# The combination of a mixture of experts, moved from a block of its own into the block of the experts

**Trace summary.** One profiled execution on the slowest core, in us unless ns is written; L12 is line 12 of the kernel. 1 busy time (PEld: TensorE's weight loads), 2 busy tenths in 40 slices (PEclk: granted clock), 3 DMA queues, 4 the chain that ended last, 5 costly groups with the idle time before them and its releaser, 6 DMA issues. The chain is left out here.

```text
span 3543.9 us, 59895 instructions
## 1 busy us (share of the span) xinstructions
PE 3007.5 (85%) x26727; PEld 2046.0 (58%) x26727; DVE 1130.1 (32%) x1816; ACT 548.0 (15%) x994; POOL 214.4 (6%) x200
## 2 busy tenths in 40 slices
PE   7998588888787999996799999995797866887875
PEld 2544478888533444443799999984343634544442
DVE  4233578778442010336211111012203723100112
ACT  0001234333201000001100100100201611100001
POOL 1110111111100000000100000001000001000000
PEclk8997699999979999997799999997898987999997
DMA  8522321111405424722477777711211006999994
GB/s 313 182 103 89 85 60 53 53 53 29 162 1 122 136 71 113 268 82 106 166 281 253 254 263 276 259 69 60 97 48 66 1 0 255 425 428 427 426 427 177
DMA packets 242296, 596.96 MB, mean 168 GB/s; under 512 B 25717, under 2 KB 132759, under 8 KB 226553
## 3 DMA queue, kind: packets, MB, share of 16 engines
q1 hardware_dynamic: 210008, 488.85, 37.4%
q0 software_dynamic: 18400, 49.87, 4.9%
q10 hardware_dynamic: 13632, 54.40, 3.9%
HBM read 548.33 MB, written 44.73 MB: 167 GB/s over the span
## 5 line engine op out<-in xcount | busy, mean ns | idle before, releaser
L2712 PE MATMUL ps<-moe_xt,moe_wb 128*128 128x152 f32 (+1 forms) x3168 | 448.8, 303 | 1.7 <-DVE moe_xt L2893 1.1
L2712 PEld LDWEIGHTS ps<-moe_xt,moe_wb 128*128 128x128 f32 x3168 | 435.0, 191 | 11.3 <-issue 1.5
L1653 PE MATMUL ps<-ffn_h,ffn_wb 128*128 128x512 f32 x704 | 304.2, 595 | 17.8 <-PEq L1548 15.5
L2371 PE MATMUL ps<-hier_wb,hier_xt 128*64 128x256 f32 x2048 | 246.1, 396 | 74.0 <-DMA hier_wb<-in_expert_w_up 41.3
L2371 PEld LDWEIGHTS ps<-hier_wb,hier_xt 128*64 128x64 f32 x2048 | 162.5, 143 | 168.8 <-issue 66.8
L1653 PEld LDWEIGHTS ps<-ffn_h,ffn_wb 128*128 128x128 f32 x704 | 134.2, 191 | 187.8 <-issue 187.8
L867 PE MATMUL ps<-AT,X 64*64 64x64 f32 x4608 | 161.4, 227 | 34.2 <-DVE X L1159 30.1
L2719 PE MATMUL ps<-moe_hT,moe_wb 128*128 128x152 f32 x1408 | 187.6, 293 | 0.0
L2719 PEld LDWEIGHTS ps<-moe_hT,moe_wb 128*128 128x128 f32 x1408 | 183.3, 190 | 0.0
L867 PEld LDWEIGHTS ps<-AT,X 64*64 64x64 f32 x4608 | 152.0, 141 | 47.6 <-DVE X L1159 34.9
L1721 PE MATMUL ps<-ffn_g,ffn_wd 128*128 128x512 f32 x352 | 153.0, 598 | 3.0 <-PEq L1616 3.0
(11 more groups left out here) (494 smaller groups left out, 4008.5 us busy)
## 6 DMA issues: line engine op xcount, KB each, us to landing
moe_wb<-in_moe_w SPq DMA_DIRECT2D x54, 2048.0 KB, 10.3
hier_wb<-in_expert_w_gate SPq DMA_DIRECT2D x32, 2048.0 KB, 37.1
hier_wb<-in_expert_w_up SPq DMA_DIRECT2D x32, 2048.0 KB, 38.0
hier_wb<-in_expert_w_down SPq DMA_DIRECT2D x32, 2048.0 KB, 38.4
moe_wb<-in_moe_w SPq DMA_DIRECT2D x27, 1536.0 KB, 8.8
ada_late<-in_ada_w ACTq DMA_DIRECT2D x8, 3072.0 KB, 9.9
ffn_wb<-in_ffn_w SPq DMA_DIRECT2D x22, 1024.0 KB, 7.7
ada_rest<-in_ada_w POOLq DMA_DIRECT2D x64, 256.0 KB, 3.2
```

Of the source, the lines that this page charges most:

```text
L1653: mm = pe.matmul(k.ps[:, bank + q, :], wb[:, j, q, c, o * P:(o + 1) * P], h[:, c, :], start=c == 0, stop=c == KC - 1)
L2371: mm = pe.matmul(k.ps[both_halves(a), bank, 0:256], xs[:, c, :], wb[:, slot, at:at + 256], start=c == 0, stop=c == KC - 1)
L2712: mm = pe.matmul(k.ps[:, bank, 0:width], wb[:, slot, at:at + P], xs[:, c, :], start=c == 0, stop=c == KC - 1)
```

**Starting point.**

| what | us |
|---|---|
| device time, median of 3 (lowest to highest) | 3539.58 (3536.91 to 3546.32) |
| time of the profiled execution | 3545.75 |
| its span | 3543.9 |
| first expert block's first matmul with weights | 1724.88 |
| the further block's last result rows: first store issued | 2427.71 |
| `combine`: first gather issued | 2442.18 |
| `combine`: last addition to `x` begins (16 operations, 4.23 us) | 2468.63 |
| layer norm: first matmul | 2473.18 |

**Reference program.**

```python
DN_ALPHA = (2 * DEPTH) ** 0.25            # DEPTH = 2
# for each token: top-2 of 8 experts, softmax over the two logits gives w
# expert e:  y_e = (silu(h @ w1[e]) * (h @ w3[e])) @ w2[e]
# moe = w[0] * y_(first) + w[1] * y_(second)
# x = layer_norm(DN_ALPHA * x + gate * moe)
```

**Patch.** The four parts of `combine` become methods of a class, and the first expert stage calls them at the end of the programs of GpSimd, VectorE and TensorE in the experts' own block. The scaling of `x` moves to VectorE's program ahead of the first expert. The gathers wait on two semaphores: one that ScalarE raises when the stores of the eight experts have landed, and one that counts the stores of the further blocks (a block that is left out counts as stored). `yg` (16 KB of each partition) lives as long as the blocks. The second expert stage goes on calling `combine`, which does what it did.

```diff
+class Combine:
+    def gather(self, pool):
+        k, r = self.k, self.r
+        for q in range(NT):
+            pool.wait_ge(k.prod_v.sem, k.prod_v.at(q - 1))
+            for j in range(2):
+                pool.indirect_dma_start(
+                    out=self.yg[:, q % 2, j, :], out_offset=None, in_=r.out_d,
+                    in_offset=bass.IndirectOffsetOnAxis(ap=r.dest[:, 2 * q + j:2 * q + j + 1], axis=0)
+                ).then_inc(k.gathered[q % 2].sem, 16)
+
+    def scale_x(self, dve):
+        if self.alpha != 1.0:
+            dve.tensor_scalar(self.k.x[:, :, :], self.k.x[:, :, :], self.alpha, None, ALU.mult)
+            dve.drain()
...
@@ stage_first_moe
+            joined = Combine(k, r, k.mod[:, 1, 5 * KC:6 * KC, 0], DN_ALPHA, blocks)
-            over_stored = sem("over_stored")
+            over_stored, main_stored = sem("over_stored"), sem("main_stored")
...
                     overflow_pairs(pool, r, body)
+                    pool.wait_ge(main_stored, 1)
+                    pool.wait_ge(over_stored, Signal.HEAD + 32 * OVER)
+                    joined.gather(pool)
...
                     overflow_pairs(pe, r, body)
+                    joined.turn(pe)
...
                     for a in range(2):
                         act.wait_ge(y_stored[a], 16 * E)
+
+                    act.sem_inc(main_stored, 1)
...
                     for n in range(3):
                         x_rounds(0, n)
+                    joined.scale_x(dve)
                     for b in range(E):
...
                     overflow_pairs(dve, r, body)
-
-        combine(k, r, k.mod[:, 1, 5 * KC:6 * KC, 0], DN_ALPHA)
+                    joined.add(dve)
+
+            joined.close()
```

More of the change, by code:

```diff
@@ L2186, in route @@
             k.stored[j].base += 32
[L2189 to L2240, removed]
@@ new lines, with __init__, add, add_tile @@
+class Combine:
+    def __init__(self, k, r, gate, alpha, stack):
+        self.k, self.r, self.gate, self.alpha = k, r, gate, alpha
+        self.yg = k.sb(f"{r.name}_yg", [P, 2, 2, D], stack=stack)
+    def gather(self, pool):
[11 more added lines that the diff above has]
+            dve.drain()
+    def add(self, dve):
+        k, r, yg, gate = self.k, self.r, self.yg, self.gate
+        def add_tile(q):
+            dve.wait_ge(k.prod_v.sem, k.prod_v.at(q + 1))
+            x = k.x[:, :, q * P:(q + 1) * P]
+            src = k.ps[:, q % 2 * 2:q % 2 * 2 + 2, :].rearrange("p a (c n) -> p (a c) n", n=P)
+            if gate is None:
+                dve.tensor_tensor(x, src, x, ALU.add).then_inc(k.free_v.sem, 1)
+            else:
+                for c in range(KC):
+                    ins = dve.scalar_tensor_tensor(x[:, c, :], src[:, c, :], gate[:, c:c + 1], x[:, c, :],
+                                                   ALU.mult, ALU.add)
+                ins.then_inc(k.free_v.sem, 1)
+        for q in range(NT):
+            a, b = yg[:, q % 2, 0, :], yg[:, q % 2, 1, :]
+            dve.wait_ge(k.gathered[q % 2].sem, k.gathered[q % 2].at(32 * (q // 2 + 1)))
+            dve.tensor_scalar(a, a, r.weight[:, q, 0:1], None, ALU.mult)
+            dve.drain()
+            dve.scalar_tensor_tensor(a, b, r.weight[:, q, 1:2], a, ALU.mult, ALU.add)
+            dve.drain().then_inc(k.v_for_t.sem, 1)
+            if q:
+                add_tile(q - 1)
+        add_tile(NT - 1)
+    def turn(self, pe):
+        k = self.k
+        for q in range(NT):
+            pe.wait_ge(k.v_for_t.sem, k.v_for_t.at(q + 1))
+            pe.wait_ge(k.free_v.sem, k.free_v.at(q - 1))
+            for c in range(KC):
+                mm = pe.transpose(k.ps[:, q % 2 * 2 + c // 4, c % 4 * P:c % 4 * P + P],
+                                  self.yg[:, q % 2, 0, c * P:(c + 1) * P], k.square("ident"))
+            mm.then_inc(k.prod_v.sem, 1)
+    def close(self):
+        k = self.k
@@ L2245, in combine, with _ @@
             k.gathered[j].base += 16 * NT
+def combine(k, r, gate, alpha):
+    with ExitStack() as s:
+        c = Combine(k, r, gate, alpha, s)
+        with k.nc.Block() as block:
+            @block.gpsimd
+            def _(pool):
+                c.gather(pool)
+            @block.vector
+            def _(dve):
+                c.scale_x(dve)
+                c.add(dve)
+            @block.tensor
+            def _(pe):
+                c.turn(pe)
+        c.close()
 def stage_hier(k, h):
```

**Estimate beforehand.** The prediction took a chain of store, hand-over and gather, not an engine, to bound the changed stretch. Earlier gathers (4.5 us) and the moved scaling (1.5 us) gave 6 us off 3539.6: 3533.6 us, range 3526.5 to 3541.

**Outcome.** The edit hardly moved the run time (-0.28%).

| | before | after |
|---|---|---|
| device time, median of 20 runs (us) | 3542.79 | 3532.91 |
| lowest to highest | 3535.95 to 3548.07 | 3525.72 to 3537.16 |
| span of the profiled execution | 3543.9 | 3530.3 |

The ratio is 0.9972, with a 95% interval of 0.9965 to 0.9979: some 10 us, or 0.28%, came off.

What follows compares the result with a forecast made beforehand.

Steps and rivals of the forecast that it cites:

- The time of 3533.6 us: Whole kernel after the change: predicted time 3533.6 us, range 3526.5 to 3541; within 0.3% given 0.83.
- the 6 of the prediction's sum: Whole kernel: 4.5 us from earlier gathers plus 1.5 us from the scaling, 6 us of 3539.6, or 0.17%.
- The chain of store, hand-over and gather as the limit: From 2427.71 to 2450.47: no engine is the limit; TensorE, VectorE and ScalarE wait for this chain.
- ScalarE's loop as what holds the gathers: Between last stores and first gather: gathers still wait for ScalarE's way through five left-out blocks, ending near 2437 to 2438.
- the other 4.5 us: Ahead of the first gather: removing meeting and entry into the next block starts the gathers some 4.5 us sooner.
- the last of five instruction fetches: After the stores, near 2440.4: this fetch belongs to the entry into the next block, the first four to the loop.
- The bound of 8.7 us for the gap: Between the stores' traffic and the first gather: at most 8.7 us comes off, 10.2 us with the scaling's 1.5.
- The end that the prediction read, near 2433.5: Last stores: their 1 MB has moved by about 2431.2, and the small traffic that follows ends near 2433.5.
- The scaling beside the gather's issue: First gather's issue: 2.47 us beside the scaling where the next took 0.94, so about 1.5 us comes off.
- No cost in the scaling's new place: Ahead of the first gating: the scaling's 2.29 us fall into a wait of 4.84 us and cost nothing.
- Everything behind the first weighting the same: Gathers, weighting, transposes and additions, to 2472.9, keep their length, and so does all after them.
- The rival, code fetched on the chain when the engines leave the loop: Behind the loop: GpSimd, VectorE and TensorE each pay a fetch of about 3.5 us; time 3544 us; no separate chance.

**Why the time fell, and where the prediction's reasons were right and wrong.**

**Main cause.** The gathers no longer wait for TensorE's walk out of the loop of further blocks. Five of its six blocks are skipped, and with a small mark on each engine at every skip TensorE left the loop 14.4 us after the first of the last stores was issued, ScalarE after 4.6 us; the stores had landed after 5.9 us. Before, the meeting of all engines made GpSimd's gathers wait for that. After, they wait for the stores alone and start 6.67 us after the first store's issue in place of 14.47: 7.80 of the 9.90 us that came off between that issue and the first step behind the next layer norm's sum. Two runs show it from both sides. Holding the changed kernel's gathers until TensorE had left the loop brought the start back to 14.02 us and the time to 0.9994 of the kernel before (0.9981 to 1.0007), where the change has 0.9972 (0.9965 to 0.9979). Leaving the combination in its own block and cutting the loop from three turns to one gave 6.89 us and 0.9976 (0.9966 to 0.9986).

**The time of 3533.6 us: near by luck.** The measured median is 3532.91 us, but 9.9 us came off and not the 6 of the prediction's sum. The 6 us were taken from 3539.6, a median of three executions, and the median of 20 lies 3.2 us above it; the two errors nearly cancel.

**The chain of store, hand-over and gather as the limit: right, but for TensorE's part in it.** The prediction took this stretch to be bound by the chain and nothing else; the differences along the chain add up to 9.90 us, 0.70 of them the clock's (below), and the medians differ by 9.88. It also had TensorE wait for the chain. In the hand-over it was the other way round: the chain waited for TensorE.

**ScalarE's loop as what holds the gathers: wrong.** The prediction let ScalarE's walk through the loop keep the gathers back until about 10 us after the store's issue, and gave the other 4.5 us to the meeting and the entry into the next block. With the marks, meeting and entry took 0.95 us to the first gather, and ScalarE had left the loop before its stores had landed. TensorE's walk wasn't in the prediction's account at all, though in the trace of the kernel before VectorE's scaling, the first operation behind the meeting, has TensorE's sequencer as the end of its wait. So the term was 4.5 us where it measured 7.8. The reading behind it failed too: the prediction gave the last of five instruction fetches (packets of the instruction queue, 16 KB each) to the entry into the next block, but with the gathers in the experts' block and held until TensorE had left the loop, five fetches came ahead of the first gather all the same.

**The bound of 8.7 us for the gap: it held.** It was the distance from the end of the stores' traffic to the first gather, and 7.8 us came off: the first gather is now issued 1.3 us after that traffic. The end that the prediction read, near 2433.5, falls on an instruction packet; the stores' own traffic ends near 2433.1, some 9.1 us ahead of the gather.

**The scaling beside the gather's issue: right in mechanism, a little small.** The term was 1.5 us; the way from the first gather to the first weighting fell by 1.86 us, and by 1.71 us in the run that moved the scaling alone, with the first gather's issue at 0.94 in place of 2.47 us in both. The Trainium skill states in "SBUF — State Buffer", section "Who interferes with whom", that a `tensor_scalar` of VectorE can take the port pair it shares with GpSimd for its whole length. The rows agree as far as they go: the slow issue began at 2442.18, while the scaling ran from 2441.55 to 2443.84, and with the scaling gone it took 0.94 us.

**No cost in the scaling's new place: right.** VectorE's wait ahead of the first gating went from 4.84 to 2.64 us, and the gating started 0.33 us after ScalarE's operation in both kernels. The prediction looked at VectorE's wait alone. That the scaling slowed no DMA issue of GpSimd in its new place too was close: the last of the eight issues that scatter the token lists there ended at 1723.52, and the scaling began at 1723.56.

**Everything behind the first weighting the same: nearly.** The combination itself took 0.46 us longer, and the layer norm's first sum 0.70 us less: TensorE's granted clock was 0.50 (1.2 GHz) for 4.85 us of that sum before and for 3.51 us after, and 1.00 (2.4 GHz) for the rest. The shorter wait ahead doesn't explain the 0.70 us. The sum's matmuls took 9.54 us before and 8.84 after, but 8.65 us with the gathers held until TensorE had left the loop and 8.69 us with the scaling alone moved, where the first gather came as late as 14.02 and 14.28 us after the store's issue. So this term follows where in the sum the clock happened to rise, and is not shown to be a gain of the change.

**The rival, code fetched on the chain when the engines leave the loop: not seen, but close for TensorE.** The rival had GpSimd, VectorE and TensorE pay about 3.5 us each. GpSimd's first issue took 0.94 us, VectorE's first weighting came sooner after it than before, and TensorE's first transposes began 0.22 us after VectorE's first weighting and sum, where it was 0.09 before. TensorE's walk has not become short, though: it now runs beside the gathers. The last of the five instruction packets moved near 2441.4, 14.8 us after the first store's issue, where it was 12.8 us before, and the transposes began at 2442.11. If that packet is TensorE's, which the trace doesn't tell, the walk ended about when the chain needed TensorE, and a faster gather would have met it.

**What to carry to other kernels.**

Where all engines meet behind a loop with skipped turns, ask which engine walks out of it last, not which one has the last piece of work: a mark on each engine at every skip answers it in one run. The meeting itself was cheap here (under 1 us); what it cost was making GpSimd wait for TensorE, whose work it didn't need. A semaphore for the data that is really needed took that walk off the chain here, and a loop with fewer empty turns did too, where the room isn't needed. A gain of a few us in one stretch is read from the rows of that stretch; here TensorE's clock by itself moved the sum behind the stretch by up to 0.9 us from one profiled execution to the next (8.65 to 9.54).

**What the hardware showed that was not expected.**

The same five skips cost the engines very differently. Between marks, ScalarE needed 0.2 to 0.6 us and VectorE 0.3 to 1.3 us; TensorE had two gaps of 6.27 and 5.57 us (0.8 us of the first was a wait for ScalarE) and otherwise 0.6 us or less. The part of the loop that TensorE jumps over holds the matmuls of a whole block, 264 by the program, each recorded in two passes.

The Trainium skill states in "Runtime: NRT & Kernel Launch", section "Instruction fetch mechanics", that a taken branch to code outside the window that an engine holds stalls it until that code has been fetched by a DMA. The traces agree that code is fetched in this stretch: in the kernel before, the instruction queue moved five packets, 0.08 MB in all, between 2428 and 2442.2, and with one turn of the loop there were two, as the DMA view of that run from 2422 to 2430 has it:

```profile
q8 instruction: 2, 0.03, 1.5%
```

Which engine each packet was for, the traces don't tell, so that TensorE's two gaps are fetches is likely and not shown.
